# VectorE empties PSUM first in every step, x's low part is made later, weights are split at their own unit, and TensorE sums the squares of x in four column groups

**Profiler page.** How to read it: one execution, slowest core, us unless ns; L and a number is a source line. 1 busy time by engine, 2 the same in 40 slices (tenths; PEclk the granted TensorE clock), 3 DMA queues, 4 the chain that set the end, 5 groups by cost and what they waited for, 6 DMA issues and landing times.

```text
span 639.4 us, 8995 instructions; the slowest of 8 cores (632.6 to 639.4 us)
## 1 busy us (share of the span) xinstructions
PE 515.1 (81%) x3052; PEld 285.2 (45%) x3052; DVE 296.7 (46%) x469; ACT 141.3 (22%) x257; POOL 55.0 (9%) x36
## 2 busy tenths in 40 slices
PE   1599939597949898799987778699999999876662
PEld 0166626364726566455433434345645556222110
DVE  1246273727372536634467566634345304742313
ACT  0413210304040303011146635311124100000001
POOL 0244040404060100100000000000000000000000
PEclk9999969889988989799888799989999999989997
DMA  8999979959974977568469779889999999999991
GB/s 236 322 341 340 325 253 275 319 189 293 318 250 140 308 239 249 180 230 257 144 216 302 256 241 288 268 270 323 330 340 311 326 305 290 274 341 340 343 316 36
DMA packets 25790, 174.58 MB, mean 273 GB/s; under 512 B 3153, under 2 KB 3473, under 8 KB 6034
## 3 DMA queue, kind: packets, MB, share of 16 engines
q1 hardware_dynamic: 24098, 166.79, 79.6%
q10 hardware_dynamic: 1648, 7.21, 3.9%
HBM read 173.46 MB, written 0.52 MB: 272 GB/s over the span
## 4 chain that ended last, share of the span: by engine, by line
PE 55%; DMA 17%; DVE 13%; issue 6%; ACT 6%; SPq 1%; ACTq 0%; DVEq 0%
DMA raw<-in_stream 17%; PE ps L580 16%; PE ps L628 12%; PE ps L617 6%; PE ps L547 5%; PE ps L682 3%; PE ps L693 3%; DVE lo L1160 2%; DVE lo L1161 2%; PE ps L707 1%; PE ps L789 1%; PE ps L809 1%; PE ps L623 1%; PE ps L665 1%; DVE e_gate L1249 1%
## 5 line engine op out<-in xcount | busy, mean ns | idle before, releaser
L580 PE MATMUL ps<-raw,own 128*64 128x512 f32 x480 | 121.6, 634 | 0.8 <-ACT cq_F L933 0.8
L628 PE MATMUL ps<-w,hi 128*128 128x512 f32 x192 | 70.1, 450 | 31.9 <-DVE kpe_acc L1171 19.8
L547 PE MATMUL ps<-raw,small 128*2 128x256 f32 x768 | 57.9, 408 | 21.5 <-DMA raw<-in_stream 21.5
L628 PEld LDWEIGHTS ps<-w,hi 128*128 128x128 f32 x192 | 39.1, 215 | 50.3 <-issue 42.5
L617 PE MATMUL ps<-hi,w 128*128 128x290 f32 x256 | 56.4, 312 | 2.4 <-DVE k_raw L1171 2.4
L580 PEld LDWEIGHTS ps<-raw,own 128*64 128x64 f32 x480 | 31.2, 143 | 53.3 <-issue 51.2
L1171 DVE TENSOR_TENSOR ckv<-ps,ckv 128x1024 f32<-128x1024 f32 x21 | 25.7, 1223 | 56.2 <-PE ps L628 56.2
L617 PEld LDWEIGHTS ps<-hi,w 128*128 128x128 f32 x256 | 41.2, 191 | 16.1 <-issue 16.1
L870 ACT COPY ada_rows<-ps 128x256 f32<-128x256 f32 x24 | 8.9, 369 | 175.4 <-PE ps L547 175.4
L580 PE MATMUL ps<-raw,m_F 128*64 128x512 f32 x128 | 31.0, 601 | 17.9 <-DMA raw<-in_stream 17.9
L628 PE MATMUL ps<-w,lo 128*128 128x512 f32 x96 | 41.3, 430 | 0.0
(11 more groups left out here) (250 smaller groups left out, 728.8 us busy)
## 6 DMA issues: line engine op xcount, KB each, us to landing
raw<-in_stream SPq DMA_DIRECT2D x151, 1024.0 KB, 9.0
x<-in_x SPq DMA_DIRECT2D x8, 772.0 KB, 10.3
w_uk<-in_w_uk ACTq DMA_DIRECT2D x1, 2048.0 KB, 12.8
w_uv<-in_w_uv ACTq DMA_DIRECT2D x1, 2048.0 KB, 14.8
bias_bc<-in_bias_bc ACTq DMA_DIRECT2D x15, 128.0 KB, 7.7
blob<-in_blob SPq DMA_DIRECT2D x1, 640.0 KB
kpe_raw<-in_w_kpe SPq DMA_DIRECT2D x1, 512.0 KB, 15.5
x_own<-in_x_own ACTq DMA_DIRECT2D x1, 512.0 KB, 11.1
```

The lines of the kernel that those rows point to most:

```text
L547: ins_ = mm(ps[32 * k:32 * k + 2, bank, 0:MC], silu_c[:, 4 * a + k, :], raw[:, u % RAWS, k * MC:k * MC + MC], start=a == 0, stop=a == 3)
L580: ins_ = mm(ps[row:row + OWN, bank, :], tokens[:, k, :], raw[:, u % RAWS, k % 2 * N:k % 2 * N + N], start=k < 2, stop=k >= 2 * UNITS_OF[ki ...
L628: ins_ = mm(ps[:, b + t, :], h[x_part][:, rows], wk[:, w_part, kk * N:kk * N + N], start=kk == 0 and n == 0, stop=kk == 1 and n == 2)
```

**Timings so far.**

| | value |
|---|---|
| time, median of 3 runs | 638.88 us (637.77 to 639.81) |
| profiled execution, its own time | 640.99 us |
| span of the slowest core (core 2); all cores | 639.4 us; 632.6 to 639.4 us |
| mean granted TensorE clock of the cores | 0.935 to 0.941 |
| TensorE matmul busy | 515.1 us (81%) |
| VectorE, ScalarE, GpSimd busy | 296.7, 141.3, 55.0 us |
| of GpSimd: adding squares (L526, 128x768) | 15 adds, 30.6 us, mean 2039 ns |
| DMA | 174.58 MB, mean 273 GB/s; slices that are full move about 340 GB/s |
| DMA while the rounds run, from 80 to 280 us, in stretches of 40 us | 277, 254, 237, 265, 209 GB/s |
| PE busy in the same five stretches | 29.4, 29.7, 31.2, 36.4, 33.4 us |
| granted clock in them | 0.87, 0.86, 0.84, 0.96, 0.91 |

**Task.**

```python
def _rmsnorm(x, g):
    y = xf * lax.rsqrt(jnp.mean(xf * xf, axis=-1, keepdims=True) + EPS)
    return y * g

shift, scale, gate = jnp.split((silu(c) @ w_ada + b_ada)[:, None, :], 3, axis=-1)
h = _rmsnorm(x, norm_g) * (1 + scale) + shift        # and the same for ctx with c_ctx
z = h @ w_in + b_in                                  # D_MODEL 2048
c_q, c_kv, k_pe, gate_a, q_s, k_s, v_s, gate_b, mg_a, mg_b = jnp.split(z, offsets, axis=-1)
# MLA branch from c_q, c_kv, k_pe; windowed GQA branch from q_s, k_s, v_s
out = (sigmoid(mg_a) * ((a_heads * silu(gate_a)) @ w_branch_a)
       + sigmoid(mg_b) * ((b_heads * silu(gate_b)) @ w_branch_b)) @ w_out
x = x + gate * out
return _rmsnorm(x, final_g)
```

**Patch.**

- In a step VectorE does the jobs' sums first.
- A round's `hi` is planned one step later than before and its two `lo` parts in two different steps (one and two steps later than before).
- Weight units are parted at their own unit (VectorE and GpSimd one step behind), no longer up to three steps ahead.
- The squares: GpSimd adds nothing any more. TensorE multiplies each pair of squared blocks by a block of ones, in four column groups (two blocks times two halves of 384 tokens), in eight new jobs ("sq"), and VectorE adds each result into `sq_rows`. The job "rms" selects and sums rows of it; it comes at step 92 (before: 99).
- The constants move from step 88 to 72, and a few waits order the reuse of `k_rot`.
- The other 64 jobs stay 11 steps to six and end at step 126 (before: 128).

```diff
--- before.py
+++ after.py
@@ -34,6 +34,7 @@
 N = 512
 MC = 256
 UNIT = 1024
+SQ = TOK // 2
 PAIRS = HEADS // 2
 SWA_TILES = SWA_HEADS // 2
 KB_MLA = TOK // P
@@ -104,17 +105,21 @@
 
 
 KPE_JOB, CKV_JOB = 4, 5
-JOBS = [(m, i) for m in range(ROUNDS) for i in range(8)]
-JOBS.insert(48, ("rms", 0))
+JOB0 = 11
+X_BEFORE = {1: 0, 5: 1, 11: 2, 18: 3, 25: 4, 31: 5, 36: 6, 40: 7}
+JOB_STEP = {(m, i): JOB0 + 11 * (8 * m + i) // 6 for m in range(ROUNDS) for i in range(8)}
+
+for _g, _m in X_BEFORE.items():
+    JOB_STEP["sq", _m] = max(2 * _g + 6, JOB0 - 1)
+JOB_STEP["rms", 0] = JOB_STEP["sq", ROUNDS - 1] + 6
+JOBS = sorted(JOB_STEP, key=lambda x: JOB_STEP[x])
 JOB_NO = {x: j for j, x in enumerate(JOBS)}
 RMS = JOB_NO["rms", 0]
 N_JOBS = len(JOBS)
-JOB0 = 11
 
 
 def job_step(m, i):
-    j = JOB_NO[m, i]
-    return JOB0 + 11 * j // 6
+    return JOB_STEP[m, i]
 
 
 PE_AT, ACT_AT, DVE_AT = {}, {}, {}
@@ -125,7 +130,8 @@
         steps.setdefault(at, []).append((stage, i))
 
 
-X_BEFORE = {1: 0, 5: 1, 11: 2, 18: 3, 25: 4, 31: 5, 36: 6, 40: 7}
+for _m, _i in JOBS:
+    plan(job_step(_m, _i), "job", JOB_NO[_m, _i], dve=1)
 for _g, _m in X_BEFORE.items():
     plan(2 * _g + 2, "x", _m)
 for _x in CHUNKS:
@@ -146,20 +152,18 @@
     if _x in BIAS_NO and BIAS_NO[_x] + 2 < len(BIASED):
         plan(_l, "bias", BIAS_NO[_x] + 2, act=3)
 for _m in range(ROUNDS):
-    _s = last_unit("scale", _m) + 2 * (_m > 0)
+    _s = last_unit("scale", _m)
     plan(_s, "shift_cols", _m)
     for _k in (2 * _m, 2 * _m + 1):
-        plan(_s, "h", _k)
-        plan(_s, "h_lo", _k, dve=_m > 0)
-    for _kind, _free in (("ksv", KPE_JOB - 1), ("ckv", 7)):
+        plan(_s + 3 * (_m > 0), "h", _k)
+        plan(_s + (4 + _k % 2) * (_m > 0), "h_lo", _k)
+    for _kind in KV_KINDS:
         _u = AT[_kind, 0, _m]
         if _kind == "ckv":
             plan(_u, "ckv_row", _m, dve=_m > 0)
-        plan(_u - 1 if _m < 2 else max(_u - 3, job_step(_m - 2, _free) + 2), "split", _u)
+        plan(_u, "split", _u, dve=_m > 0)
 plan(AT["ksv", 0, 0] + 1, "kpe_w")
-plan(88, "consts")
-for _m, _i in JOBS:
-    plan(job_step(_m, _i), "job", JOB_NO[_m, _i], dve=1)
+plan(72, "consts")
 _s = job_step("rms", 0)
 plan(_s + 2, "rms")
 plan(_s + 3, "rstd")
@@ -242,6 +246,10 @@
     plan(last_unit("wo", _n), "wo_out", _n, act=3 * (_n < 3), dve=_n < 3)
 
 
+
+for _x in DVE_AT.values():
+    _x.sort(key=lambda x: x[0] != "job")
+
 TB_STAGES = ("row_bc", "v_T", "kpe_rope", "ckv_F", "swa_probs", "qn_T", "qpe_T", "swa_values", "qabs", "mla_probs", "mla_out", "gate_bc", "m_T")
 TB = [x for s in sorted(PE_AT) for x in PE_AT[s] if x[0] in TB_STAGES and (x[0] != "mla_out" or x[1] == 0)]
 TB_NO = {x: i for i, x in enumerate(TB)}
@@ -300,7 +308,8 @@
         mT = at("mT", 83.25, [OWN, D])
         v_f = at("v_f", 85.75, [P, 2, KC])
         rstd = at("rstd", 90.5, [P, TOK + KB_MLA])
-        sq_sum = at("sq_sum", 93.75, [P, TOK])
+        sq_rows = at("sq_rows", 93.75, [P, SQ])
+        sq_sel = at("sq_sel", 95.25, [P, 2, P])
         e_gate = at("e_gate", 93.75, [P, 4 * OWN])
         ada_rows = at("ada_rows", 96.75, [P, 2, MC])
         bias_bc = at("bias_bc", 98.75, [P, N])
@@ -397,7 +406,7 @@
             "c_in small_in const_in kpe_in uk_in uv_in late_in stored")
         vector_step, scalar_step = sems("vector_step scalar_step")
         const_made, silu_exp, silu_made, silu_ready = sems("const_made silu_exp silu_made silu_ready")
-        squared, sq_added, x_root, x_rstd, scale_ready, own_ready = sems("squared sq_added x_root x_rstd scale_ready own_ready")
+        squared, sq_sel_made, x_root, x_rstd, scale_ready, own_ready = sems("squared sq_sel_made x_root x_rstd scale_ready own_ready")
         row_ready, col_ready, col_out, shift_in, h_hi, h_lo = sems("row_ready col_ready col_out shift_in h_hi h_lo")
         sel_made, row_added, kv_scaled, kv_added, ckv_fixed, kpe_scaled, kpe_added = sems(
             "sel_made row_added kv_scaled kv_added ckv_fixed kpe_scaled kpe_added")
@@ -518,14 +527,6 @@
                         g.wait_ge(hi_done, KV_NO[i] + 1)
                         r, h, l = lo_columns(i, True)
                         g.tensor_tensor(l, r, f(h), ALU.subtract).then_inc(lo_pool, 1)
-                    elif stage == "x":
-                        for k in (2 * i, 2 * i + 1):
-                            g.wait_ge(squared, k + 1)
-                            if k:
-                                g.wait_ge(sq_added, k)
-                                g.tensor_tensor(sq_sum[:, :], sq_sum[:, :], sq[:, k % 2, :], ALU.add).then_inc(sq_added, 1)
-                            else:
-                                g.tensor_copy(sq_sum[:, :], sq[:, 0, :]).then_inc(sq_added, 1)
 
         @block.tensor
         def _(pe):
@@ -589,13 +590,22 @@
                 (m, i), b = JOBS[j], job_banks(j)
                 if j >= 2:
                     pe.wait_ge(kv_out, j - 1)
+                if m == "sq":
+
+                    pe.wait_ge(squared, i + 1)
+                    pe.wait_ge(const_made, 1)
+                    for p in range(4):
+                        ins_ = mm(ps[32 * p:32 * p + 32, b, 0:SQ], ones[:, 0:32], sq[:, p // 2, p % 2 * SQ:p % 2 * SQ + SQ], start=True, stop=True)
+                    ins_.then_inc(kv_full, 1)
+                    return
                 if m == "rms":
-                    pe.wait_ge(sq_added, KT)
-                    pe.wait_ge(const_made, 1)
-                    mm(ps[:, b, :], ones[:, :], sq_sum[:, 0:N], start=True, stop=True)
-                    mm(ps[:, b + 1, 0:CTX], ones[:, :], sq_sum[:, N:TOK], start=True, stop=True)
+                    pe.wait_ge(kv_out, JOB_NO["sq", ROUNDS - 1] + 1)
+                    pe.wait_ge(sq_sel_made, 4)
+                    mm(ps[:, b, 0:SQ], sq_sel[:, 0, :], sq_rows[:, :], start=True, stop=True)
+                    mm(ps[:, b, SQ:N], sq_sel[:, 1, :], sq_rows[:, 0:N - SQ], start=True, stop=True)
+                    mm(ps[:, b + 1, 0:CTX], sq_sel[:, 1, :], sq_rows[:, N - SQ:SQ], start=True, stop=True)
                     for t in range(KB_MLA):
-                        ins_ = mm(ps[:, b + 1, CTX + t:CTX + t + 1], sq_sum[:, t * P:t * P + P], ones[:, 0:1], start=True, stop=True)
+                        ins_ = mm(ps[:, b + 1, CTX + t:CTX + t + 1], sq_rows[:, t % 3 * P:t % 3 * P + P], sq_sel[:, t // 3, 0:1], start=True, stop=True)
                     ins_.then_inc(kv_full, 1)
                     return
                 if i == 0:
@@ -870,10 +880,10 @@
                         act.copy(ada_rows[:, i % 2, :], ps[:, row_bank(kind, c), 0:MC]).then_inc(row_ready, 1)
                     elif stage == "x":
                         act.wait_ge(x_in[i], 16)
-                        for k in (2 * i, 2 * i + 1):
-                            if k >= 2:
-                                act.wait_ge(sq_added, k - 1)
-                            act.activation(sq[:, k % 2, :], x[:, k, 0:TOK], ACT.Square).then_inc(squared, 1)
+                        if i:
+                            act.wait_ge(kv_full, JOB_NO["sq", i - 1] + 1)
+                        act.activation(sq[:, 0, :], x[:, 2 * i, 0:TOK], ACT.Square)
+                        act.activation(sq[:, 1, :], x[:, 2 * i + 1, 0:TOK], ACT.Square).then_inc(squared, 1)
                         act.copy(own[:, 2 * i:2 * i + 2, :], x[:, 2 * i:2 * i + 2, OWN0:OWN0 + OWN])
                     elif stage == "h":
                         m, kk = i // 2, i % 2
@@ -1100,6 +1110,12 @@
                         dve.wait_ge(small_in, 16)
                         edge(ts(sink8, sink8, 1.0 / SWA_SCALE, None, ALU.mult))
 
+                        n = edge(dve.memset(sq_sel[:, :, :].rearrange("p h n -> p (h n)"), 0.0))
+                        after(n)
+                        for p in range(4):
+                            q = slice(32 * p, 32 * p + 32)
+                            dve.tensor_copy(sq_sel[q, p % 2, :], pair[q, 0:1].broadcast_to([32, P])).then_inc(sq_sel_made, 1)
+
                         n = edge(dve.memset(sel[:, :, :, :].rearrange("p h v n -> p (h v n)"), 0.0))
                         after(n)
                         for half in range(2):
@@ -1164,6 +1180,13 @@
                         dve.wait_ge(kv_full, i + 1)
                         if m == "rms":
                             ts(rstd[:, :], two_banks(job_banks(i))[:, 0:TOK + KB_MLA], 1.0 / D, EPS, ALU.mult, ALU.add).then_inc(kv_out, 1)
+                        elif m == "sq":
+                            src = ps[:, job_banks(i), 0:SQ]
+                            if j:
+                                dve.wait_ge(kv_out, JOB_NO["sq", j - 1] + 1)
+                                tt(sq_rows[:, :], src, sq_rows[:, :], ALU.add).then_inc(kv_out, 1)
+                            else:
+                                dve.tensor_copy(sq_rows[:, :], src).then_inc(kv_out, 1)
                         else:
                             dst, src = job_out(j, job_banks(i))
                             if m:
@@ -1193,6 +1216,7 @@
```

(4 more changed lines are left out.)

**Outcome.** Run time went down by 6.9%.

The changed kernel takes 594.51 us (median of 4 runs, 591.80 to 596.32) against 638.45 us for the kernel before, measured in the same runs: ratio 0.9306, 95% interval 0.9258 to 0.9353, so 43.9 us less. The forecast was 601 us, 590 to 618. In some executions one die shows a lower granted clock and the time is some per cent longer; the medians and ratios of this document leave these out.

What follows compares the result with a forecast made beforehand. TensorE was taken to set the pace during the rounds, stopped by VectorE's late sums. Terms: -36 us waits, -10 half clock, +6 small jobs, +2 reciprocals = -38, giving 601 us, range 590 to 618.

Steps and rivals of the forecast that it cites:

- The stop and its size: TensorE in each round: stands still once, waiting for VectorE's late PSUM sums; 35.8 us of waits, nearly all expected back.
- half clock: TensorE behind each stop: clock falls from full to half, first job 5.46 us against 2.98; five restarts cost about 10 us.
- The change puts the sums first: VectorE: sums that free PSUM banks go ahead of other work; one of three remedies for the 36 us and 10 us.
- the low parts in two steps: VectorE: x's low parts spread over two steps; one of three remedies, with no size of its own.
- GpSimd's adds off, low parts short again: GpSimd loses 30.6 us of adds; VectorE's low part of 512 columns takes 2.29 us beside them, 0.74 us beside idle GpSimd.
- The strongest way to slower: Later weight and low parts make TensorE wait each round, 5 us plus half-clock restart, eight times: 655 us; slower 0.03.
- The small jobs: TensorE: eight added jobs of four 384-column matmuls, about 0.4 us each, 0.8 us with the gap, 6 us in all.
- The reciprocals of the norm: VectorE: still held for over 5 us by the reciprocals; the sum's +2 us term.

**Why the prediction was right in its range and missed the strongest cause.**

**The main cause of the gain is the place of the weight parts.** The kernel before parted a round's weight units up to three steps ahead of their own unit, in the steps in which x was parted. VectorE, which works in program order, first waited 3.4 us (5.8 us in another round, 2.4 of them because the weights had not arrived for ScalarE) for ScalarE's high part of the weights, then made x's low parts while GpSimd was busy on the same weights and on the squares, and only then took the sum that would free TensorE's PSUM banks. Parting the weights at their own unit, and nothing else, brought the kernel from 639.15 to 598.95 us (ratio 0.9373, 0.9352 to 0.9393), 40 of the 44 us. From 60 us to the end of the rounds VectorE's wait for ScalarE's weights was 19.4 us in the kernel before; with only the order or only the squares changed it stayed (21.1 and 18.8 us), and so, but for 12 us each, did the time (627.9 and 627.5 us). With only x's low parts moved the wait was still 13.5 us and the time fell to 612.9 us, so the wait alone does not set the time, and the gains of single moves do not add up. How much of the 40 us is the wait and how much the low parts' slowness beside GpSimd was not separated; the one move ends both. No kernel made all the other changes and left the weights where they were, so it is shown that the weights' move is enough for 40 us, and not that it is needed.

**The stop and its size: right.** The prediction said that TensorE is stopped once a round by VectorE's late sums, for 36 us, and pays another 10 us at half clock when it restarts. TensorE's idle time from 80 us to the end of the rounds fell from 41.3 to 2.8 us. Its busy time there fell from 189.8 to 179.0 us. The squares' jobs (about 3 us in this stretch) and the two units that moved behind it (3.7 us) nearly cancel, so some 10 us is the clock, whose mean in the stretch rose from 0.90 to 0.99 of 2.4 GHz.

**"The change puts the sums first", as the first remedy: wrong.** The prediction named three remedies, the sums first, the low parts in two steps and the adds off GpSimd, and not the place of the weights. The order in a step alone gave 12 us (627.9 us), and taking it out of the changed kernel cost nothing (593.8 against 594.5 us). The low parts alone were the strongest of the three, 26 us (612.9 us). The pile lies in the steps ahead of the sum's, where being first in one's own step is no help; two PSUM pairs bridge a job's time, 2 to 3 us, and not a stretch of 12 us.

**GpSimd's adds off, low parts short again: a partial cause.** The prediction read the stretching rightly: 1.7 to 2.3 us against 0.74 us for one low part of 512 columns. But with only the squares moved the kernel took 627.5 us. Of the 7.0 us that GpSimd ran in one such round (115.97 to 122.97 us) 2.8 us were its own parting of weights, and that stays as long as the weights are parted there.

**The strongest way to slower: the true remedy taken for the danger.** The prediction feared that parting weights later would make TensorE wait for them in each round, 655 us. No such wait is in the trace after. The second `ksv` unit is number 22 and the job that first needs it stands at step 25, so a unit parted at its own step is ready two steps ahead. That could have been counted from the plan. The row that named the remedy also stood in the trace before: VectorE's wait of 3.36 us for ScalarE's cast of weights, just ahead of x's low parts. The prediction began its account at 117.7 us, behind that wait.

**The small jobs: 6 us forecast, about 5 measured, with a misread row.** TensorE starts its next work 0.64 us after a job of four such matmuls begins (66.93 to 67.57 us), eight times 5.1 us. The prediction took a row of sixteen 256-column instructions in 0.97 us for sixteen matmuls. The trace has two instructions for each of these matmuls (768 for the 384 that the kernel issues), so the row is eight of them, and by it four of 384 columns take 0.73 us and not 0.4; the gap of 0.4 us that the prediction added made up for that. The four column groups work side by side: a small job is eight instructions in the trace, and at the rate of the jobs of twelve (512 columns each, 2.98 us at full clock) eight of 384 columns one behind the other would take 1.5 us, an estimate from these rows. The Trainium skill, page "TensorEngine Tiling (Array Packing)", section "Theoretical Speedup", gives up to fourfold for a dimension of at most 32; the trace agrees in kind, 0.64 us against the estimate of 1.5.

**The reciprocals of the norm, "over 5 us" of VectorE and 2 us in the sum: charged though the kernel before already paid for them.** They take 5.0 us there too (246.45 to 251.46 us), and TensorE waited 2.35 us for the key sum behind them, a wait that is not in the prediction's 36 us. Left as it was it would have changed nothing, so the +2 us had no ground; in the changed kernel it went. There the reciprocals take 5.01 us (193.14 to 198.15 us), beside the long jobs of 3.0 us with 1 us of stream between them, and TensorE is busy without a pause from 186 to 200 us. With only the places changed they fall beside the key jobs of 1.8 us, and TensorE waits 2.2 us for a sum behind them. This is what the traces show of why moving the squares is worth about 5 us on top of the places (ratio 0.9295 against 0.9379): TensorE's idle time from 80 us to the end of the rounds is 2.2 us instead of 8.9. The rest of that difference, 4.5 us with 3.2 us of waits on the stream among it, was not traced to a cause, and none of the 5 us was tried by a kernel of its own.

**The sum.** Forecast: 36 us of waits and 10 us of half clock back, 6 us for small jobs and 2 us for the reciprocals spent, 38 us less. The medians fell by 43.9 us. The two traced executions differ by 48.1 us: TensorE's idle time over the whole span fell by 41.1 us (38.5 of them from 80 us to the end of the rounds), and its busy time by 7.0 us, which is 5 us for the small jobs against some 12 us, 10 of them the clock in the rounds and the rest put down to the clock elsewhere. So against the traces the terms for idle time (5 us), for the clock (2 us), for the reciprocals (2 us) and for the small jobs (1 us) all erred to the same side. That the total still came within 6 us of the medians rests on the stop's size, which was read rightly, and not on the remedies.

**What to carry to other kernels.**

Work done "ahead" on an engine that works in order is not free: its wait for another engine stops all that is planned behind it, here the sums that free PSUM. Put a part at the latest step that still feeds its user, count the steps to that user, and look first at the idle time in front of a pile, not only at the work in it. When an engine's stop is charged to a sum, ask what the summing engine waited for before it.

**What the runs showed of the hardware.**

In these traces a VectorE instruction with two SBUF inputs is held up by GpSimd's elementwise work, and one that reads PSUM is not. A low part of 512 columns takes 0.74 us beside an idle GpSimd and 1.7 to 2.4 us beside a busy one; a sum of 1024 columns out of PSUM takes 1.21 us beside a busy GpSimd and 1.23 us beside an idle one. In the kernel with only the places changed, the two lie side by side; GpSimd's timeline, then VectorE's:

```profile
111.24 1.68 POOL L520 TENSOR_TENSOR w<-raw,w 128x448 fp32r<-128x448 f32 x1
```

```profile
109.91 1.99 DVE L1046 TENSOR_TENSOR w<-raw,w 128x576 fp32r<-128x576 f32 x1
111.82 1.21 DVE L1171 TENSOR_TENSOR ckv<-ps,ckv 128x1024 f32<-128x1024 f32 x1
```

The Trainium skill, page "SBUF — State Buffer", section "SBUF: two separate sides", describes the cause as a pair of ports that one of the two engines holds for a whole instruction. These rows agree: an instruction of VectorE that meets GpSimd is not slowed in proportion, it ends about 0.55 us behind the end of one of GpSimd's (in the kernel before, 119.37 us behind GpSimd's 118.81, and 123.52 behind 122.97), while the sum with one input in PSUM keeps its time.

TensorE restarted below full clock behind the stops of 2.1 us and more ahead of a job of twelve (granted clock 0.50 from 125.6 to 131.0 us, behind 6.6 us without work; 1.00 from 132.3 us on), so a stop cost more than its length: that job took 5.46 us instead of 2.98 behind stops of 6.6 and 8.8 us, 5.11 behind one of 10.0 us, and 4.34 and 4.42 behind stops of 3.3 and 2.1 us, at a mean granted clock of 0.50 to 0.67. Together that is the 10 us of the prediction.
